# The first tile's late weights rounded by DMA straight into their ring, in a hybrid decoder block

**Profile.** How to read it: one execution, slowest core, us unless ns; L and a number is a source line. 1 busy time by engine, 2 the same in 40 slices (tenths; PEclk the granted TensorE clock), 3 DMA queues, 4 the chain that set the end, 5 groups by cost and what they waited for, 6 DMA issues and landing times.

```text
span 2028.6 us, 30166 instructions; the slowest of 8 cores (1997.7 to 2028.6 us)
## 1 busy us (share of the span) xinstructions
PE 1374.3 (68%) x8044; PEld 604.6 (30%) x8044; DVE 1289.8 (64%) x2435; ACT 1061.8 (52%) x1881; POOL 402.6 (20%) x388
## 2 busy tenths in 40 slices
PE   0058787878835473567787745777777278895898
PEld 0013333333313131222333322333333123342343
DVE  4446665766665676666989857788998678332122
ACT  0213333333256467667685676776857769324432
POOL 1000001010012332223343222333322224000000
PEclk9969988999857585788999867998999599997899
DMA  9408877777358986588769744566896257563244
GB/s 159 87 21 109 112 102 94 136 128 132 63 136 140 169 162 117 104 151 154 153 148 212 153 79 86 133 143 141 168 209 149 60 115 150 156 199 108 88 146 146
DMA packets 430997, 264.57 MB, mean 130 GB/s; under 512 B 363440, under 2 KB 397232, under 8 KB 429104
## 3 DMA queue, kind: packets, MB, share of 16 engines
q1 hardware_dynamic: 406912, 202.86, 46.8%
q0 software_dynamic: 19312, 43.00, 14.3%
q10 hardware_dynamic: 4608, 16.78, 3.5%
HBM read 209.08 MB, written 35.65 MB: 121 GB/s over the span
## 4 chain that ended last, share of the span: by engine, by line
PE 29%; DVE 26%; DMA 16%; ACT 14%; issue 12%; SPq 2%; DVEq 1%; ACTq 0%; POOL 0%; POOLq 0%
PE ps L367 29%; DMA s_BIGB<-s_BIGB 11%; ACT s_BIGB L587 11%; DVE s_BIGB L789 10%; DVE s_BIGB L974 6%; ACT L587 2%; DVE s_BIGA L789 2%; DVE s_BIGB L798 2%; DVE s_BIGA L793 2%; DVE s_st L804 1%; DMA s_BIGB<-xr 1%; DMA s_BIGB<-pos 1%; SPq L1182 1%; DMA out<-s_BIGA 1%; DMA s_BIGA<-s_BIGB 1%
## 5 line engine op out<-in xcount | busy, mean ns | idle before, releaser
L587 ACT ACTIVATE s_BIGB<-ps 128x512 f32<-128x512 f32 (+4 forms) x1105 | 681.8, 689 | 328.0 <-PE ps L367 201.6
L367 PE MATMUL ps<-s_BIGA 128*128 128x512 bf16 (+1 forms) x2688 | 645.6, 393 | 45.2 <-DVE s_BIGA L793 23.1
L974 DVE TENSOR_TENSOR_SCAN s_BIGB<-s_BIGB 128x257 bf16<-128x257 f32 (+1 forms) x576 | 408.4, 752 | 249.6 <-ACT s_BIGB L587 232.6
L367 PE MATMUL ps<-s_BIGA,s_BIGB 128*128 128x512 bf16 x1472 | 376.7, 415 | 205.0 <-DVE s_BIGA L793 119.3
L1111 POOL TENSOR_TENSOR s_BIGB<-s_BIGB 128x512 bf16<-128x512 bf16 (+1 forms) x288 | 347.2, 1206 | 796.1 <-ACT s_BIGB L587 795.9
L789 DVE TENSOR_TENSOR s_BIGB<-s_BIGB 128x512 bf16<-128x512 bf16 (+3 forms) x678 | 384.4, 606 | 5.6
L367 PEld LDWEIGHTS ps<-s_BIGA 128*128 128x128 bf16 x2688 | 255.7, 101 | 346.6 <-issue 88.6
L367 PEld LDWEIGHTS ps<-s_BIGA,s_BIGB 128*128 128x128 bf16 x1472 | 148.7, 104 | 402.4 <-issue 268.7
L367 PE MATMUL ps<-s_BIGB,s_VV 128*64 128x128 bf16 x2176 | 129.6, 244 | 157.7 <-DMA s_BIGB<-s_BIGB 115.4
L367 PE MATMUL ps<-s_KT,s_sqT 64*128 64x512 bf16 (+1 forms) x576 | 122.4, 416 | 141.8 <-ACT s_BIGB L587 132.6
L789 DVE TENSOR_TENSOR s_BIGB<-ps,s_BIGB 128x256 f32<-128x256 f32 (+2 forms) x176 | 89.2, 541 | 178.5 <-PE ps L367 172.0
(11 more groups left out here) (72 smaller groups left out, 769.7 us busy)
## 6 DMA issues: line engine op xcount, KB each, us to landing
s_BIGA<-wbf SPq DMA_DIRECT2D x184, 512.0 KB, 4.0
wbf<-wsrc POOLq DMA_DIRECT2D x52, 512.0 KB, 7.4
s_BIGB<-xr ACTq DMA_DIRECT2D x32, 512.0 KB, 4.3
s_BIGB<-xt POOLq DMA_DIRECT2D x16, 512.0 KB, 9.7
s_BIGA<-xt SPq DMA_DIRECT2D x32, 256.0 KB, 5.1
out<-s_BIGA SPq DMA_DIRECT2D x32, 256.0 KB, 3.6
s_BIGA<-win POOLq DMA_DIRECT2D x7, 1024.0 KB, 38.1
s_BIGB<-s_BIGB SPq DMA_TRANSPOSE x320, 3.5
```

The source lines that it names most:

```text
L367: return pe.matmul(out, lhsT, rhs, start=start, stop=stop, skip_group_check=True)
L587: t_.up(act.activation(out=out, in_=in_, func=func, **kw), *name)
L974: t_.up(dve.tensor_tensor_scan(out=RUN[u % 2][:, hh, 0:n + 1], data0=o[:, 0, hh, 0:n + 1], data1=o[:, 1, hh, 0:n + 1], initial=first, op0= ...
```

**Timings so far.**

- time before, median of 3 runs (range): 2056.57 us (2014.24 to 2065.73)
- profiled execution: 2030.12 us
- its span, slowest core: 2028.6 us
- TensorE busy: 1374.3 us (68%)
- VectorE busy: 1289.8 us (64%)
- ScalarE busy: 1061.8 us (52%)
- GpSimd busy: 402.6 us (20%)
- loads `s_BIGA<-wbf` by SyncE's queue: 184, 512 KB each, 4.0 us to landing (median)
- conversions `wbf<-wsrc` by GpSimd's queue: 52, 512 KB each, 7.4 us to landing (median)
- HBM read, written: 209.08 MB, 35.65 MB

**Computes.**

```python
h = rms_norm(x, g_mix)
rq, rk, rv, rg, sq, sk, sv = split(h @ w_in)
ro = rms_norm(chunkwise_retention(rotary(rq), rotary(rk), rv)) * silu(rg)
so = stick_breaking_attention(rms_norm(sq), rms_norm(sk), sv)   # 8 heads, strictly causal
x = x + concat(ro, so) @ w_out
m = rms_norm(mem, g_mem)                                        # 256 memory tokens
x = x + softmax(norm(rms_norm(x) @ w_xq) @ norm(m @ w_xk).T) @ (m @ w_xv) @ w_xo
x = x + square(relu(rms_norm(x) @ w_up)) @ w_down               # hidden 4096
```

**Patch.** No chunk is converted beforehand. The first 52 loads of the ring (memory tokens and first tile) are done by GpSimd's software DMA from the fp32 source straight into the ring, rounded on the way. When a chunk of the first tile is first used, SyncE's queue writes its buffer to `wbf`; the buffer is refilled only after that write has landed. Tiles two to four load from `wbf` as before. The eight chunks of the memory tokens are used once and not written back.

```diff
+def keep_plan():
+    begun = {}
+    for s, pieces in enumerate(PLAN):
+        for p in pieces:
+            if p[0] in ('op', 'xq', 'x2', 'up', 'dn') and p[1] == 0:
+                begun.setdefault(chunk_for(*p[:3]), s)
+    keeps = [[] for _ in PLAN]
+    for q, s in begun.items():
+        keeps[s].append(q)
+    return keeps
...
+    def chunk_in(q):
+        return (first_in[q % RING], 16 * (q // RING + 1)) if q < N_CHUNKS else (ring_in[q % RING], 16 * ((q - N_CHUNKS) // RING + 1))
...
         def weights(kind, t, n):
             q = chunk_for(kind, t, n)
-            pe.wait_ge(ring_in[q % RING], 16 * (q // RING + 1))
+            pe.wait_ge(*chunk_in(q))
             return WRING[q % RING]
...
-        def round_chunk(c):
-            pool.dma_start(out=wbf[c], in_=wsrcd[c]).then_inc(cast_out[c], 16)
+        def round_chunk(q):
+            if q >= RING:
+                kind, t, n = CHUNKS[q - RING][1]
+                pool.wait_ge(pe_done, at['dn', t, n, 1] if kind == 'dn' else at[kind, t, n])
+                if kind not in ('xk', 'xv'):
+                    pool.wait_ge(kept_out[CHUNKS[q - RING][0]], 16)
+            pool.dma_start(out=WRING[q % RING], in_=wsrcd[CHUNKS[q][0]]).then_inc(first_in[q % RING], 16)
...
             if kind == 'rk' and b % 2 == 0 and b:
                 if b // 2 + 2 < 16:
                     pool.wait_ge(pe_done, at['sq', b - 1])
                     load_tokens(b // 2 + 2)
-                for _ in range(1 if b < 14 else 2):
-                    round_chunk(CAST_ORDER[cast])
-                    cast += 1
...
+        pool.wait_ge(pe_done, at['sq', 31])
+        for q in range(RING):
+            round_chunk(q)
...
             t_.up(pool.tensor_tensor(out=w, in0=w, in1=o, op=ALU.mult), 'g', u)
-            if u % 3 == 0 and cast < N_CHUNKS:
-                round_chunk(CAST_ORDER[cast])
-                cast += 1
+            for q in LOADS[u]:
+                if q < N_CHUNKS:
+                    round_chunk(q)
...
             for p in pieces:
                 fill(p)
+            for q in KEEPS[s]:
+                sp.wait_ge(*chunk_in(q))
+                sp.dma_start(out=wbf[CHUNKS[q][0]], in_=WRING[q % RING]).then_inc(kept_out[CHUNKS[q][0]], 16)
             for q in LOADS[s]:
+                if q < N_CHUNKS:
+                    continue
                 kind, t, n = CHUNKS[q - RING][1]
                 sp.wait_ge(pe_done, at['dn', t, n, 1] if kind == 'dn' else at[kind, t, n])
-                sp.wait_ge(cast_out[CHUNKS[q][0]], 16)
+                sp.wait_ge(kept_out[CHUNKS[q - RING][0]], 16)
+                sp.wait_ge(kept_out[CHUNKS[q][0]], 16)
                 sp.dma_start(out=WRING[q % RING], in_=wbf[CHUNKS[q][0]]).then_inc(ring_in[q % RING], 16)
```

More of the change, by code:

```diff
@@ L27 @@
 N_CHUNKS = 52
-CAST_ORDER = list(range(28)) + list(range(36, 44)) + list(range(28, 36)) + list(range(44, 52))
 RING = 4
@@ L174 @@
 LOADS = load_plan()
+def keep_plan():
[8 more added lines that the diff above has]
+    return keeps
+KEEPS = keep_plan()
+assert all(s < N_UNITS for s, qs in enumerate(LOADS) for q in qs if q < N_CHUNKS)
 def build_program(at):
@@ L309, in build_program @@
     rkT_in, rqT_in, skT_in, sqT_in, roT_in = (sem(n + "_in") for n in ("rkT", "rqT", "skT", "sqT", "roT"))
-    cast_out = [sem("cast%d_out" % i) for i in range(N_CHUNKS)]
+    kept_out = [sem("kept%d_out" % i) for i in range(N_CHUNKS)]
     ring_in = [sem("ring%d_in" % i) for i in range(RING)]
+    first_in = [sem("first%d_in" % i) for i in range(RING)]
+    def chunk_in(q):
+        return (first_in[q % RING], 16 * (q // RING + 1)) if q < N_CHUNKS else (ring_in[q % RING], 16 * ((q - N_CHUNKS) // RING + 1))
     wk_in = [sem("wk%d_in" % i) for i in range(3)]
@@ L1084, in gpsimd_program @@
         load_tokens(2)
-        cast = 0
         for kind, b in order:
@@ L1144, in sync_program @@
         sp.dma_start(out=MEMT, in_=memt_v).then_inc(mem_in, 16)
-        for q in range(RING):
-            sp.wait_ge(cast_out[CHUNKS[q][0]], 16)
-            sp.dma_start(out=WRING[q], in_=wbf[CHUNKS[q][0]]).then_inc(ring_in[q], 16)
         sp.wait_ge(pool_done, at['sweep'])
```

**Outcome.** The edit cost 1.6% of the run time.

The kernel after took 2052.44 us (median of 4 runs, 2045.42 to 2096.81), the kernel before 2047.33 us (4 runs, 2014.24 to 2065.73). Some runs of both had the cores of one die at a lower granted clock; without them the ratio after to before is 1.0161, 95% interval 1.0113 to 1.0208: the change made the kernel 1.6% slower.

What follows compares the result with a forecast made beforehand. The prediction took the projection stage's chain to run through DMA engines filled by conversions, with TensorE never far behind. From 2,025 us, minus 27 for that stage, plus 7 for slower sweep transposes: 2,005 us, range 1,968 to 2,048.

Steps and rivals of the forecast that it cites:

- Added DMA work in the first tile: First tile of the sweep: 44 fp32 reads and write-backs, less 28 conversions and 44 bf16 loads; slower transposes cost 7 us.
- The price of a direct load: First tile of the sweep: an fp32 read that rounds on the way takes about the 3.4 us of a conversion.
- the 28 conversions of the sweep: First tile of the sweep: these go, offsetting new DMA work; each took 3.4 us of all 16 engines.
- Waits for weights should stay rare.: First tile of the sweep: the ring's lead of four chunks, about 28 us, covers the 6.1 us a conversion took to land.
- GpSimd's new waits fall where it idles.: Sweep: GpSimd's added waits for TensorE and for the write-back fall in its idle time; no separate cost given.
- The strongest way to a slower kernel: Sweep: late write-backs stall GpSimd before its product, 2 us for each of 40 reloads: 2,085 us; slower by over 2%: 0.09.
- The first stage: 27 us saved.: Projection stage: without conversions, 34 us can go over some 14 pairs of blocks; token loads stay, so 27 us is taken.
- The saving per pair of blocks: Projection stage: about 2.4 us a pair, from 27.9 us to the 25.5 us of a pair without a transpose on the chain.

**Why the prediction was wrong.**

It forecast 2,005 us, 1% less; the kernel became 1.6% slower. The main cause: from unit 83 to unit 124 of the sweep, the 16 DMA engines got some 20 loads that read fp32 and round, and some 20 write-backs in place of as many bf16 loads. They were then 100% busy, 74% before, the sweep's transposes landed 6.7 us after issue instead of 3.6, TensorE and ScalarE together waited 103 us for them instead of 28 (all on core 0), and the stretch took 178.0 us instead of 145.2 (means of eight cores). With all conversions kept and only the direct loads put in it took 166.5 us, with only the write-backs put in 151.0 us. With bf16 loads by GpSimd in the same places of its queue, with the same waits, it took 148.6 us, so the transfer that reads fp32 and rounds is what costs most.

- **Added DMA work in the first tile: "some 50 us of DMA time spread over 90 units", priced at 7 us.** This step failed. The price of a direct load was right (3.4 us estimated; 3.3 with the direct loads alone, 3.9 in the kernel after), but two things were not. The sum offset the new work by the 28 conversions of the sweep, all of which come before unit 83; behind it there was nothing to offset. And it was never set against what the stretch could hold. An estimate from the measured prices: 21 direct loads at 3.3 us are 69 us of new DMA time, and the write-backs, 1.7 us each, take about what the bf16 loads had taken, against 37 us of idle DMA time before. That is 32 us too much, near the 33 us lost. The estimate has a limit: by the same sum the direct loads alone (69 us more, less some 37 us for bf16 loads at the 1.8 us that one cost by GpSimd's queue) would have fitted and cost nothing, and they cost 21 us. So the transposes suffered even where idle DMA time was left.
- **"Waits for weights should stay rare."** They did: no wait for a direct load stands among the waits of that stretch. It was the wrong thing to guard; the transposes, which use the same DMA engines, paid.
- **"GpSimd's new waits fall where it idles."** In effect right: it waited 37 us for write-backs in that stretch on core 0, yet with six buffers in the ring instead of four, where this wait is gone, the stretch took 178.4 us, and with its wait for TensorE's fill gone too 175.2 us. The strongest way to a slower kernel that the prediction named, a stall of GpSimd on the write-back, was therefore not the one by which it came.
- **The first stage: 27 us saved.** The mechanism was right: without conversions no long transpose stood on the chain between the pairs, and the last token load started 15 us earlier (443.4 against 458.8 us, means of eight cores). The size was off, in two places. The saving per pair of blocks was taken from the slowest core, whose pairs took 27.9 us, as 2.4 us; in the mean of the cores a pair went from 26.1 to 24.9 us. And of the 15 us won, 8 were lost again behind the last token load: from there to the first unit of the sweep it took 104.0 us and not 96.1. The four first direct loads are issued at once in that piece, and a transpose of 12.82 us stood on the chain right behind them. Other kernels bear that out: it took 104.8 us with the direct loads alone put into the kernel before, 94.9 us with the write-backs alone. But with the same four loads by GpSimd's queue as bf16 it was still 102.7 us, with a transpose of 9.37 us at the same place. In the kernel before, SyncE issued these four behind its last transposes (at 551.93 us on core 0); GpSimd issues them some 30 us earlier, among those transposes. So most of these 8 us come with the place, and not with the rounding.
- **Left out: the sweep's own conversions.** They had held up units 0 to 62; without them and with direct loads instead the stretch fell from 281.2 to 265.9 us, also with the last 24 chunks converted in the first stage (266.1 us). The prediction counted them only as an offset.

The sum as measured, in the order of time (first stage, units 0 to 62, 62 to 83, 83 to 124, the rest): -7.5 - 15.3 + 2.8 + 32.8 + 2.1 = +15 us, where the prediction had -27 and +7.

The Trainium skill, "DMA: Bandwidth & Descriptors", section "SWDGE vs HWDGE vs iDMA", says that software- and hardware-generated transfers feed different internal queues of each DMA engine, which takes turns between them. By that, transposes in the one queue would be slowed by loads in the other. The traces agree that they are (3.6 to 5.2 us to landing with the direct loads alone), but with bf16 loads in the software queue a transpose landed after 3.7 us: it depends on what the other queue carries. The same page, section "Anatomy of one DMA — SWDGE (gpsimd) path", fits a software DMA at 2.0 us plus bytes over 436,000 per us. An estimate from it is 3.2 us for 512 KB and 4.4 us for the 1 MB that is read; the traces had 4.2 us for the bf16 load and 6.1 to 7.2 us for the fp32 one, and the measurement decides.

**What to carry to other kernels.**

When work moves onto a shared engine, book it by stretches, not over the whole phase: the idle time of that engine in the densest stretch against the new work that falls there. An offset counts only where it stands. An overfilled stretch lost time here, but a fit is no safety: the direct loads alone cost 21 us with 13% of the DMA time still idle. And ask who else uses the engine: a prefetch with enough lead is safe itself, while the small latency-bound transfers beside it, here transposes, pay. A wait that shows 37 us on an engine with slack may cost nothing; a run with spare buffers tells.

**What the runs showed that was not expected.**

A software DMA that reads 1 MB of fp32 and writes 512 KB of bf16 into on-chip memory held all 16 DMA engines for 3.3 us, one that moves the same 512 KB as bf16 for 1.8 us. Beside the first a transpose landed after 5.2 us with the engines 87% busy, while a write-back in the transposes' own queue left it at 4.2 us with the engines 92% busy. Why the rounding transfer harms them more at a lower busy share was not tried.

TensorE's clock fell along with the waits. In units 83 to 124 on core 0 the granted clock was 0.96 before and 0.80 after, and 0.93 with the bf16 loads by GpSimd; TensorE was busy 105.0 us before and 124.6 us after with the same matmuls. How much of the 33 us lost is the clock's was not taken apart. One place shows it: behind the late transpose at 994.14 us TensorE had stood idle for 2.65 us, and its next matmuls of 512 columns ran at 1.2 GHz (first row: 7 in 2.95 us), while those 3.5 us later ran at 2.4 GHz again (second row: 8 in 1.90 us). Timeline of the kernel after:

```profile
1002.86 2.95 PE L389 MATMUL ps<-s_BIGA 128*128 128x512 bf16 x7 [0.33 <-issue]
...
1006.40 1.90 PE L389 MATMUL ps<-s_BIGA 128*128 128x512 bf16 x8
```
